# The per-head RMS norm of a recurrence: sums through a ones weight, roots and reciprocals on every partition

### What does this kernel compute?

```python
def rmsnorm(x, g):
    xf = x.astype(jnp.float32)
    y = xf * lax.rsqrt(jnp.mean(xf * xf, axis=-1, keepdims=True) + EPS)
    return (y * g.astype(jnp.float32)).astype(x.dtype)

def mixer_c(h, S0, w_in, lb, gn_g, w_out):
    z = h @ w_in
    qx, fx, ix, gx = jnp.split(z, 4, axis=-1)
    ...
    S, o = hgrn2_chunk(S0.astype(jnp.float32), q, k, v, logf)
    o = rmsnorm(o, gn_g).reshape(Bsz, T, C_WIDTH).astype(h.dtype) * jax.nn.silu(gx)
    return o @ w_out, S.astype(h.dtype)
```

### Which lines change?

`norm_sums` takes the squares as the moving operand against a weight of ones, a third at a time, which gives every frame's sum on all partitions in the bank that held the head's outputs. `root` is called three times and writes 128x384 roots into KD; `finish` takes the reciprocal of them in place, 128x384 at a time, and multiplies. `norm_cast` and `diagonal` are gone.

```diff
             def norm_sums():
-                need(pe, s_oq, T("hgrn") * N3 + N3)
-                need(pe, s_vk, T("vk"))
-                for t in range(NT):
-                    mm = nc.tensor.matmul(PS[:, 2, TH + t:TH + t + 1], AM[:, t, :], ones[:, 0:1], start=True, stop=True)
-                mm.then_inc(s_cm, 1)
-
-            def norm_cast():
-                need(pe, s_cd, T("hgrn") + 1)
-                need(pe, s_og, T("hgrn") * N3 + N3)
                 for n in range(N3):
+                    need(pe, s_oq, T("hgrn") * N3 + n + 1)
+                    need(pe, s_og, T("hgrn") * N3 + n + 1)
                     mm = nc.tensor.matmul(PS[:, 3 + n, 0:TH], ones[:, :],
-                                          KD[:, TPT * n:TPT * n + TPT, :].rearrange("p a b -> p (a b)"), start=True, stop=True)
-                    mm.then_inc(s_cb, 1)
+                                          AM[:, TPT * n:TPT * n + TPT, :].rearrange("p a b -> p (a b)"), start=True, stop=True)
+                    mm.then_inc(s_cm, 1)
...
-            def root():
-                need(act, s_cm, T("hgrn") + 1)
-                act.activation(rt[:, 0:NT], PS[:, 2, TH:TH + NT], ACT.Sqrt, bias=eps[:, 0:1], scale=1.0 / P).then_inc(s_cr, 1)
+            def root(n):
+
+                need(act, s_cm, T("hgrn") * N3 + n + 1)
+                if n == N3 - 1:
+                    need(act, s_sm, T("hgrn") + 1)
+                act.activation(KD[:, TPT * n:TPT * n + TPT, :], PS[:, 3 + n, 0:TH].rearrange("p (a b) -> p a b", b=P),
+                               ACT.Sqrt, bias=eps[:, 0:1], scale=1.0 / P).then_inc(s_cr, 1)
...
-            def diagonal():
-                need(dve, s_cr, T("hgrn") + 1)
-                link(dve, T, dve.reciprocal(ri[:, 0:NT], rt[:, 0:NT]))
-                dve.tensor_tensor(KD[:, :, :], ident[:, :].unsqueeze(1).to_broadcast([P, NT, P]),
-                                  ri[:, 0:NT].unsqueeze(2).to_broadcast([P, NT, P]), ALU.mult).then_inc(s_cd, 1)
-
             def finish(h):
+
                 for n in range(N3):
-                    need(dve, s_cb, T("hgrn") * N3 + n + 1)
+                    need(dve, s_cr, T("hgrn") * N3 + n + 1)
+                    r = KD[:, TPT * n:TPT * n + TPT, :].rearrange("p a b -> p (a b)")
+                    link(dve, T, dve.reciprocal(r, r))
                     o = X[:, h, third(n)]
-                    dve.scalar_tensor_tensor(out=o, in0=o, scalar=sm("gn"), in1=PS[:, 3 + n, 0:TH], op0=ALU.mult,
-                                             op1=ALU.mult).then_inc(s_cn, 1)
+                    dve.scalar_tensor_tensor(out=o, in0=o, scalar=sm("gn"), in1=r, op0=ALU.mult, op1=ALU.mult).then_inc(s_cn, 1)
```

More of the change, by code:

```diff
@@ L282, in encoder @@
         s_cr = sem("s_cr")
-        s_cd = sem("s_cd")
-        s_cb = sem("s_cb")
         s_cn = sem("s_cn")
@@ L1428, in vturn @@
                 T.add("vk")
-                if n == 0:
-                    need(pe, s_cr, T("hgrn"))
                 for tt in range(TPT):
@@ L1439, in level @@
                     if lv == 0:
-                        need(pe, s_cn, T("hgrn") * N3)
+                        need(pe, s_cr, T("hgrn") * N3)
                     else:
@@ L1530, in step @@
                         norm_sums()
-                    if i == 11:
-                        norm_cast()
                 if pp is not None:
@@ L1622, in step @@
                     if i == 10:
-                        root()
+                        for m in range(N3):
+                            root(m)
                     if i == 11:
@@ L1759, in step @@
                             sample_states()
-                        if i == 11:
-                            diagonal()
                     if pp is not None and k == "g":
@@ L1769, in c_dve @@
             with dve.Fori(0, CH // 2 - 1) as i:
-                T.enter(i, hi=8, gs=2 * N3, dc=2 * (1 + LEVELS + 1 + 1), lv=2 * N3 * (LEVELS + 1), mg=2 * N3 * (LEVELS + 1),
+                T.enter(i, hi=8, gs=2 * N3, dc=2 * (1 + LEVELS + 1 + N3), lv=2 * N3 * (LEVELS + 1), mg=2 * N3 * (LEVELS + 1),
                         ss=2 * PT_TILES, hgrn=2)
```

### Where does the old version spend its time?

The page is one execution under the profiler, slowest core; times in us unless marked ns, Lnnn a source line. Parts: engine busy times, 40 slices in busy tenths (PEclk is TensorE's granted clock), DMA queues, the critical chain, the costliest instruction groups (busy, mean ns, idle before and its releaser), DMA issues.

```text
span 3231.5 us, 45626 instructions
## 1 busy us (share of the span) xinstructions
PE 3024.0 (94%) x18140; PEld 2946.3 (91%) x18140; DVE 1483.2 (46%) x2545; ACT 684.1 (21%) x1112; POOL 134.9 (4%) x218
## 2 busy tenths in 40 slices
PE   6998699889999999997999999987989999999996
PEld 5997578889999999997999999986979999999996
DVE  6887674343333333337355454544253333333335
ACT  3111563121111111113112222211131111111111
POOL 4000220010000000001000000000010000000001
PEclk9999799989999999998999999987989999999998
DMA  4112322011111111111111111102111111111111
GB/s 125 46 39 65 137 73 86 33 40 40 47 40 44 42 40 52 40 36 76 46 41 41 41 41 41 41 21 86 39 40 40 41 46 40 46 40 40 53 33 59
DMA packets 47625, 162.78 MB, mean 50 GB/s; under 512 B 8432, under 2 KB 15904, under 8 KB 44624
## 3 DMA queue, kind: packets, MB, share of 16 engines
q1 hardware_dynamic: 42992, 148.45, 13.5%
q10 hardware_dynamic: 3456, 8.91, 0.8%
q0 software_dynamic: 992, 2.62, 0.4%
HBM read 142.63 MB, written 18.92 MB: 50 GB/s over the span
## 4 chain that ended last, share of the span: by engine, by line
PE 87%; DVE 6%; issue 2%; ACT 2%; POOL 1%; DMA 1%; DVEq 0%; ACTq 0%; POOLq 0%; SPq 0%
PE PS L540 20%; PE PS L542 19%; PE PS L541 19%; PE PS L782 6%; PE PS L783 6%; PE PS L784 6%; PE PS L1445 4%; DVE HF L651 1%; PE PS L1215 1%; POOL SQ L438 1%; PE PS L1186 1%; PE PS L1193 1%; PE PS L1461 1%; ACT SQ L558 1%; PE PS L1483 1%
## 5 line engine op out<-in xcount | busy, mean ns | idle before, releaser
L540 PE MATMUL PS<-HAH,WH 128*128 128x384 f32 x1872 | 649.1, 347 | 22.1 <-DVE HBL L661 6.4
L541 PE MATMUL PS<-HAL,WH 128*128 128x384 f32 x1872 | 634.1, 339 | 0.0
L542 PE MATMUL PS<-HAH,WL 128*128 128x384 f32 x1872 | 633.5, 338 | 0.0
L540 PE MATMUL PS<-HBH,WH 128*128 128x384 f32 x1872 | 626.8, 335 | 0.0
L542 PE MATMUL PS<-HBH,WL 128*128 128x384 f32 x1872 | 626.5, 335 | 0.0
L541 PE MATMUL PS<-HBL,WH 128*128 128x384 f32 x1872 | 626.5, 335 | 0.0
L528 DVE TENSOR_TENSOR WL<-WR,WH 128x1024 fp32r<-128x1024 f32 x200 | 243.0, 1223 | 565.2 <-ACT WH L523 563.6
L540 PEld LDWEIGHTS PS<-HAH,WH 128*128 128x128 f32 x1872 | 358.2, 191 | 32.1 <-issue 23.6
L782 PE MATMUL PS<-UH,WH 128*128 128x384 f32 x1056 | 360.3, 341 | 5.2 <-issue 5.0
L541 PEld LDWEIGHTS PS<-HAL,WH 128*128 128x128 f32 x1872 | 358.2, 191 | 2.7 <-issue 1.8
L783 PE MATMUL PS<-UL,WH 128*128 128x384 f32 x1056 | 359.0, 340 | 0.0
(11 more groups left out here) (206 smaller groups left out, 2620.0 us busy)
## 6 DMA issues: line engine op xcount, KB each, us to landing
WR<-w_fi_in SPq DMA_DIRECT2D x88, 512.0 KB, 3.7
WR<-w_fo_in SPq DMA_DIRECT2D x44, 512.0 KB, 3.6
WR<-w_c_in SPq DMA_DIRECT2D x32, 512.0 KB, 3.9
WR<-w_ab_in SPq DMA_DIRECT2D x20, 512.0 KB, 3.8
CACHES<-k_cache_in SPq DMA_DIRECT2D x8, 1024.0 KB, 4.8
CACHES<-v_cache_in SPq DMA_DIRECT2D x8, 1024.0 KB, 6.9
X<-x_t_in SPq DMA_DIRECT2D x3, 1536.0 KB, 10.6
x_spill<-X SPq DMA_DIRECT2D x1, 4608.0 KB, 13.0
```

What stands on the lines that cost most here:

```text
L540: nc.tensor.matmul(out, wh, hh(k, third(n)), start=(k == 0), stop=False)
L541: nc.tensor.matmul(out, wh, hl(k, third(n)), start=False, stop=False)
L542: mm = nc.tensor.matmul(out, wl, hh(k, third(n)), start=False, stop=(k == KT - 1))
```

### What were the times without the change?

| what | value |
|---|---|
| time, median of 3 runs (lowest to highest) | 3236.21 us (3236.08 to 3240.31) |
| the profiled execution: its time, its span | 3233.23 us, 3231.5 us |
| mean granted TensorE clock, share of full speed | 0.967 |
| TensorE matmul busy | 3024.0 us (94% of the span) |
| VectorE busy | 1483.2 us (46%) |
| ScalarE busy | 684.1 us (21%) |
| chain that ended last | TensorE 87%, VectorE 6%, issue 2%, ScalarE 2% |
| recurrence with projections, 1586 to 2160 us: TensorE, VectorE, ScalarE busy | 563.74, 289.80, 112.55 us of 574.00 |
| last head without projections, 2160 to 2238 us: TensorE busy, granted clock | 49.65 us of 78.00, 0.70 |

### What was predicted before the run?

The prediction took TensorE as the bound in the recurrence, busy 563.74 of 574.00 us. Level 0's delay of 62 us, 11 for the lower clock and about 3 in the tail summed to +76 us; it took 3308 us, between 3280 and 3330.

### Did it help?

Slower: a run takes 2.2% more time than it did.

| | before | after |
|---|---|---|
| time, median | 3236.14 us (3233.22 to 3240.31) | 3306.93 us |
| ratio | 1 | 1.0215 (95% interval 1.0195 to 1.0236) |
| the profiled execution: time, span | 3233.23, 3231.5 us | 3304.72, 3303.0 us |
| mean granted TensorE clock | 0.967 | 0.956 |

The change makes the kernel 70 us slower.

The account below looks back on a forecast made before the run.

Parts of the forecast that it names:

- the 2.1 us a head taken from TensorE: One-column products removed from TensorE in each head of the recurrence; their 2.1 us would be lost in the wait.
- the 17 us: Upper limit of TensorE work saved in the recurrence: at most 8 x 2.1 = 17 us.
- eighteen one-column products: Products the change takes from TensorE in each head, put at 2.1 us a head.
- The price of the reciprocal: VectorE, each head's finish: 384 columns estimated at 0.15 + 384 x 0.0075 = 3.0 us, in place of 216 ns.
- the predicted 8.9: Passage from head to head: level 0 starts 8.9 us later at each of seven passages, 62 us.
- nothing on the path had slack: Between the last gate and the next head's start: no slack, level 0 beginning at 6.1 just as VectorE is done.
- The lower clock after the wait: Level 0 on TensorE after a 10 us wait: some 2 us more in six passages with projections, 11 us.
- The last head's tail: End of the last head, without projections: about 3 us longer.
- The way to the other side: Reciprocal of 128x384 only 0.55 us and sigmoid's table loaded before the g projection ends: time about 3234 us.
- The second condition: Part of the way to the other side: the sigmoid's table is loaded before the g projection ends.

### Why was the prediction right, and which of its terms were off?

The main cause of the 70 us: three reciprocals of 128x384 a head on VectorE, 2.55 us each, stand between the last gate of the next head and that head's `start`, and TensorE's level 0 waits for `start`. The changed kernel without these three instructions took 3228.6 us, 0.21% less than the kernel before (95% interval 0.07 to 0.36%), where with them it took 3305.95.

- That the 2.1 us a head taken from TensorE would be lost in the wait held in the changed kernel: TensorE came to level 0 4.3 us after the g projection in place of 6.1, and then stood 9 us. Without the reciprocals about 8 of the 17 us came through. The prediction spoke of eighteen one-column products; the code has nine, each of which the rows show as two matmuls, and the 2.1 us are right.
- The price of the reciprocal was the term most off. The prediction drew a line through the times for one and nine columns (156 and 216 ns), 7.5 ns a column and 3.0 us for 384. Measured were 2546 ns, 6.24 ns a column. In the turn shown, the start of level 0 moved from 6.1 to 13.8 us behind the end of the g projection, by 7.7 us in place of the predicted 8.9; over the seven turns it moved by 6.3 to 7.8 us, 51 together and not 62. Of the 11 us between, 7 x 3 x 0.45 = 9.5 are the reciprocal's price. The Trainium skill ("VectorE: DVE Perf Modes", section "First, the fixed hardware budget") says that the reciprocal is an iterative division with a repeat count of 8. No run here shows the repeats themselves; the trace has 2546 ns for the reciprocal against 619 for the product of the same size beside it.
- That nothing on the path had slack held but for the first turn. Before, level 0 began 0.1 to 0.4 us after `start` was done in the other turns, and 1.7 us after it in the first; after, it waited in all seven turns, 67.8 us together.
- The lower clock after the wait was put at 2 us in each of six turns, 11 us in all, from one wait of 3.87 us in the kernel before. Level 0 to level 1 took 8.45 us in place of 6.18 in the turn shown, at a granted clock of 0.50 at first; over the six turns it was 2.2 to 2.8 us each, 14.8 in all, so this term was too small by 4. With TensorE kept at work by products that nobody uses the same stretch took 6.31 us at a granted clock of 1.00 and an unchanged end of the wait, so it is the wait that lowers the clock there.
- The last head's tail was put at +3 us, without a working; it was +4.0.
- The sum was 62 + 11 + 3 = 76 us; by the measured terms it is 51 + 15 + 4 = 70, and the time rose by 70. That the point forecast, 3308 us, came within about 2 us is in part luck: it had been taken 4 us lower than the sum of its terms, with no reason given, and the errors of the terms went against each other.
- The way to the other side asked for a reciprocal of 0.55 us and an earlier table load. The first did not come: 2.55 us. The load of the sigmoid's table stayed behind the g projection, 1.28 us long, which agrees with the Trainium skill ("ScalarE: Activation LUTs", section "What ACT_TABLE_LOAD costs": about 1283 ns). The second condition was not needed: without the reciprocals the kernel came out 0.21% faster with the table load where it was, as level 0 began up to 1.5 us earlier after the g projection than before, and the part behind the last level 0 took 2.2 us less.

That it was the place and not the amount of VectorE's work is shown too: with all 24 reciprocals kept, but moved with their products behind levels 2, 4 and 6 of the next head, the kernel took 3230.95 us, 0.22% less than before (0.08 to 0.35%).

### What carries over to other kernels?

Taking work from the engine that is busy nearly all the time gave nothing here, because the work stood next to a wait for another engine and that engine got more to do ahead of it: look up what the wait is for, and add the new work to that chain, not to the busy share. A reciprocal on VectorE costs by the column (216 ns for nine columns, 2546 for 384), so the nine columns and the 1,152 columns of a head are two different operations; broadcast behind it rather than ahead of it, unless it can stand where VectorE is idle. When an operation nobody needs soon sits ahead of one that everybody waits for, move it behind: here, with the same work on VectorE, that was worth 75 us.

### What did the runs show of the hardware?

- The step of the reciprocal in the number of columns lies at 6.24 ns over 383 columns; from small ones (156 ns for one, 216 for nine) it came out as 7.5, so a line drawn through short instructions overstated it by a fifth.
- TensorE's granted clock fell to 0.50 after a wait of 9.4 us and had not after one of 1.4 us behind 8.2 us of products that nobody uses; the 18 matmul rows of level 0 took 4.21 and 2.27 us.
- The granted clock also fell to 0.50 for a short time in the middle of heads, where no wait of TensorE was over 0.9 us: in the changed kernel at 1739, 1923 and 2107 us, in the kernel before at 1811 and 1975 us. What brings it on there was not followed up.
